# Remainders of h and of the latent weights on VectorE, and another order of the first latent tiles

### What is the reference?

```python
def _rms(x, gain):
    xf = x.astype(jnp.float32)
    y = xf * lax.rsqrt(jnp.mean(xf * xf, axis=-1, keepdims=True) + EPS)
    return (y * gain.astype(jnp.float32)).astype(x.dtype)
...
def _layer(x, c, pos, conv_buf, s0, past_ckv, past_kr, p):
    B = x.shape[0]
    mod = c @ p['w_ada'] + p['b_ada']
    shift, scale, gate = jnp.split(mod, 3, axis=-1)
    h = _rms(x, p['norm_gain']) * (1 + scale[:, None, :]) + shift[:, None, :]
    (qkv_raw, z_a, beta_raw, alpha_raw, q_raw, ckv_raw, kr_raw, z_b, g_a, g_b) = _split_in(h @ p['w_in'])
...
    o_a, conv_new, s_new = _deltanet(qkv_raw, beta_raw, alpha_raw, conv_buf, s0, p)
    o_b, ckv_new, kr_new = _mla(q_raw, ckv_raw, kr_raw, pos, past_ckv, past_kr, p)
    u_a = o_a * jax.nn.silu(z_a)
    u_b = o_b * jax.nn.silu(z_b)
    merged = jax.nn.sigmoid(g_a) * (u_a @ p['w_o_dn']) + jax.nn.sigmoid(g_b) * (u_b @ p['w_o_mla'])
    y = x + gate[:, None, :] * (merged @ p['w_out'])
    return y, conv_new, s_new, ckv_new, kr_new
...
def _mla(q_raw, ckv_raw, kr_raw, pos, past_ckv, past_kr, p):
...
    ckv_new = _rms(ckv_raw, p['kv_norm'])
    kr_new = _rope(_rms(kr_raw, p['k_rope_norm']), pos)
```

### What was edited?

- The list ORDER splits each latent tile from the fourth on into two halves ("L", "Lb"), and puts transposes of finished rows between them.
- Tile 0 uses banks 2 and 3 of PSUM, tile 1 banks 0 and 1.
- ScalarE copies modulation rows earlier in each group; its rounding copy of the latent weights (WLH) goes to GpSimd.
- GpSimd's two subtractions (HL of the odd blocks, WLL) go to VectorE, WLL in single blocks.
- In the last group VectorE makes block 7's scale and bias, and ScalarE block 6's.
- The last group's columns are made after the first tile's matmuls of block 3.

```diff
--- before.py
+++ after.py
@@ -110,9 +110,13 @@
     order = []
     for t in range(NT):
         order.append(("L", t))
+        if t in (4, 5, 6):
+            order.append(("lt", t - 3))
+        if t >= N_EARLY:
+            order.append(("Lb", t))
         if t == N_EARLY:
             order.append(("lt", 0))
-        if t >= N_EARLY:
+        if t >= 6:
             order.append(("lt", t - 2))
     extra = {0: [("lt", 6), ("dec", 0)], 1: [("lt", 7), ("gc", 0)], 2: [("gt", 0)], 5: [("ss", 0)], 6: [("sx", 0)]}
     extra[9] = [("ss", 1)]
@@ -515,7 +519,9 @@
 
     def latent_bank(t):
 
-        return 6 if t == 2 else 2 * (t % 2)
+        if t < N_EARLY:
+            return (2, 0, 6)[t]
+        return 2 * (t % 2)
 
     out_banks = PS[:, 6:8].rearrange("p b (h n) -> p (b h) n", h=H // 2)
 
@@ -733,16 +739,17 @@
         x.then_inc(s_rb, 1)
         pe_mod(pe, 0)
         pe_mod_columns(pe, 0)
+        every = range(N_EARLY)
         for g in range(NGRP):
             if g < 2:
                 pe_mod(pe, g + 1)
                 pe_mod_columns(pe, g + 1)
-            pe_early_L(pe, 2 * g)
+            pe_early_L(pe, 2 * g, every)
             if g == 1:
                 pe_mod(pe, NGRP - 1)
-            pe_early_L(pe, 2 * g + 1)
-            if g == 1:
+                pe_early_L(pe, 3, every[:1])
                 pe_mod_columns(pe, NGRP - 1)
+            pe_early_L(pe, 2 * g + 1, every[1:] if g == 1 else every)
 
     def pe_mod(pe, g):
 
@@ -763,13 +770,13 @@
             x = pe.matmul(PS[:, 4, 8 * g + 2 * j:8 * g + 2 * j + 2], modr[:, j * P:(j + 1) * P], cst[:, K_SEL:K_SEL + 2], start=True, stop=True, skip_group_check=True)
         x.then_inc(s_modT, 1)
 
-    def pe_early_L(pe, k):
-
-        pe.wait_ge(s_wll, k // 2 + 1)
+    def pe_early_L(pe, k, tiles):
+
+        pe.wait_ge(s_wll, k + 1)
         pe.wait_ge((s_hl, s_hlp)[k % 2], k // 2 + 1)
         if k == 0:
             pe.wait_ge(s_xr, KD)
-        for t in range(N_EARLY):
+        for t in tiles:
             for b in range(2):
                 for x, w, first in ((HL, WLH, True), (HH, WLL, False), (HH, WLH, False)):
                     last = pe.matmul(PS[:, latent_bank(t) + b, 0:LB], x[:, k, t * P:(t + 1) * P], w[:, k, LB * b:LB * b + LB],
@@ -777,20 +784,21 @@
             if k == KD - 1:
                 last.then_inc(s_l, 1)
 
-    def pe_L(pe, t):
+    def pe_L(pe, t, b):
         if t < N_EARLY:
             return
         if t == N_EARLY:
             pe.wait_ge(s_hl, N_PARTS)
             pe.wait_ge(s_hlp, N_PARTS)
-        pe.wait_ge(s_lev, 1 if t == 4 else t - 1)
+        if b == 0:
+            pe.wait_ge(s_lev, t - 2 if t <= N_EARLY + 1 else t - 1)
         tok = slice(t * P, (t + 1) * P)
-        for b in range(2):
-            for k in range(KD):
-                for x, w, first in ((HL, WLH, True), (HH, WLL, False), (HH, WLH, False)):
-                    last = pe.matmul(PS[:, 2 * (t % 2) + b, 0:LB], x[:, k, tok], w[:, k, LB * b:LB * b + LB],
-                                     start=(k == 0 and first), stop=(k == KD - 1 and x is HH and w is WLH))
-        last.then_inc(s_l, 1)
+        for k in range(KD):
+            for x, w, first in ((HL, WLH, True), (HH, WLL, False), (HH, WLH, False)):
+                last = pe.matmul(PS[:, latent_bank(t) + b, 0:LB], x[:, k, tok], w[:, k, LB * b:LB * b + LB],
+                                 start=(k == 0 and first), stop=(k == KD - 1 and x is HH and w is WLH))
+        if b:
+            last.then_inc(s_l, 1)
 
     def pe_C(pe, u):
         pe.wait_ge(s_wlo, u + 1)
@@ -1153,7 +1161,9 @@
         pe_start(pe)
         for kind, i in ORDER:
             if kind == "L":
-                pe_L(pe, i)
+                pe_L(pe, i, 0)
+            elif kind == "Lb":
+                pe_L(pe, i, 1)
             elif kind == "C":
                 pe_C(pe, i)
             elif kind == "Q":
@@ -1171,30 +1181,29 @@
             if k >= 2:
                 act.wait_ge(s_ssq, k - 1)
             act.activation(sq[:, k % 2], xT[:, k], ACT.Square).then_inc(s_sq, 1)
-        act.wait_ge(s_ssq, KD)
-        act_latent_hi(act, 0)
+        act_modulation_rows(act, 0)
         for g in range(NGRP):
-            act.wait_ge(s_mod, g + 1)
-            if g:
-                act.wait_ge(s_modT, g)
-            act.activation(modr, PS[:, 5], ACT.Copy).then_inc(s_modr, 1)
             act.wait_ge(s_G, g + 1)
             for n, (lo, hi, _, _) in enumerate(PARTS[g]):
-                for k in (2 * g, 2 * g + 1):
+                for k in range(2 * g, 2 * g + (1 if g == NGRP - 1 else 2)):
                     act.wait_ge(s_xr, k + 1)
                     for own, a0, a1 in ((0, lo, min(hi, SAMPLE_LO)), (1, SAMPLE_LO, hi)):
                         if a1 > a0:
                             x = act.activation(xT[:, k, a0:a1], xT[:, k, a0:a1], ACT.Identity, scale=G[:, k, own:own + 1], bias=mod[:, 0, k, own:own + 1])
                     x.then_inc(s_u, 1)
+                if g == NGRP - 2:
+                    act_modulation_rows(act, g + 1)
                 act.wait_ge(s_hf, g + n + 1)
                 act.activation(HH[:, 2 * g + 1, lo:hi], xT[:, 2 * g + 1, lo:hi], ACT.Copy).then_inc(s_hh, 1)
-            if g + 1 < NGRP:
-                act_latent_hi(act, g + 1)
-
-    def act_latent_hi(act, g):
-
-        act.wait_ge(s_wl[g], 16 if g else 32)
-        act.activation(WLH[:, 2 * g:2 * g + 2], wlraw[:, 2 * g:2 * g + 2], ACT.Copy).then_inc(s_wlh, 1)
+            if g < NGRP - 2:
+                act_modulation_rows(act, g + 1)
+
+    def act_modulation_rows(act, g):
+
+        act.wait_ge(s_mod, g + 1)
+        if g:
+            act.wait_ge(s_modT, g)
+        act.activation(modr, PS[:, 5], ACT.Copy).then_inc(s_modr, 1)
 
     def act_L(act, t):
         b = latent_bank(t)
@@ -1216,7 +1225,7 @@
         if u >= 2:
             act.wait_ge(s_chunk, u - 1)
         else:
-            act.wait_ge(s_wll, NGRP)
+            act.wait_ge(s_wll, KD)
         act.activation(WH[u % 2], raw[u], ACT.Copy).then_inc(s_whi, 1)
 
     def act_silu(act, u):
@@ -1483,12 +1492,21 @@
         dve_modulation(dve, 0)
         for k in range(KD - 2, KD):
             dve.tensor_tensor(quarters(xT[:, k]), quarters(xT[:, k]), PS[:, 0:4, 0:T // 4], ALU.mult).then_inc(s_xr, 1)
+        dve_latent_lo(dve, 0)
+        dve_latent_lo(dve, 1)
         for g in range(NGRP):
-            if g:
-                dve_modulation(dve, g)
+            last = g == NGRP - 1
             for n, (lo, hi, w0, w1) in enumerate(PARTS[g]):
-                for k in (2 * g, 2 * g + 1):
-                    dve.wait_ge(s_u, k + 2 * n + 1)
+                for k in (2 * g + 1, 2 * g) if last else (2 * g, 2 * g + 1):
+                    if not last:
+                        dve.wait_ge(s_u, k + 1)
+                    elif k == 2 * g:
+                        dve.wait_ge(s_u, k + n + 1)
+                    else:
+                        for own, a0, a1 in ((0, lo, min(hi, SAMPLE_LO)), (1, SAMPLE_LO, hi)):
+                            if a1 > a0:
+                                dve.tensor_scalar(xT[:, k, a0:a1], xT[:, k, a0:a1], G[:, k, own:own + 1], mod[:, 0, k, own:own + 1], ALU.mult, ALU.add)
+                        dve.drain()
                     windows = xT[:, k, TQ * w0:TQ * w1].rearrange("p (w n) -> p w n", n=TQ)[:, :, TQ - 3:TQ]
                     x = dve.tensor_tensor(windows, windows, edge_mask[:, w0:w1], ALU.mult)
                     if hi == T:
@@ -1500,6 +1518,24 @@
                 dve.tensor_copy(HH[:, 2 * g, lo:hi], xT[:, 2 * g, lo:hi])
                 dve.drain()
                 dve.tensor_tensor(HL[:, 2 * g, lo:hi], xT[:, 2 * g, lo:hi], HH[:, 2 * g, lo:hi].bitcast(F32), ALU.subtract).then_inc(s_hl, 1)
+                if last and n == 0:
+                    dve_latent_lo(dve, 2 * g)
+                if g < 2:
+                    dve_modulation(dve, g + 1)
+                dve.wait_ge(s_hh, g + n + 1)
+                dve.tensor_tensor(HL[:, 2 * g + 1, lo:hi], xT[:, 2 * g + 1, lo:hi], HH[:, 2 * g + 1, lo:hi].bitcast(F32), ALU.subtract).then_inc(s_hlp, 1)
+                if last and n == 0:
+                    dve_latent_lo(dve, 2 * g + 1)
+            if g == 2:
+                dve_modulation(dve, g + 1)
+            if g < 2:
+                dve_latent_lo(dve, 2 * g + 2)
+                dve_latent_lo(dve, 2 * g + 3)
+
+    def dve_latent_lo(dve, k):
+
+        dve.wait_ge(s_wlh, k // 2 + 1)
+        dve.tensor_tensor(WLL[:, k], wlraw[:, k], WLH[:, k].bitcast(F32), ALU.subtract).then_inc(s_wll, 1)
 
     def dve_modulation(dve, g):
 
@@ -1925,22 +1961,13 @@
 
 
     def pool_start(pool):
-        pool.wait_ge(s_rms, 1)
-        pool_latent_lo(pool, 0)
+        pool.wait_ge(s_ssq, KD)
         for g in range(NGRP):
-            for n, (lo, hi, _, _) in enumerate(PARTS[g]):
-                pool.wait_ge(s_hh, g + n + 1)
```

(10 more changed lines are left out.)

### Where does the old version spend its time?

One profiled execution on the slowest core, in us unless ns is written; L12 is line 12 of the kernel. 1 busy time (PEld: TensorE's weight loads), 2 busy tenths in 40 slices (PEclk: granted clock), 3 DMA queues, 4 the chain that ended last, 5 costly groups with the idle time before them and its releaser, 6 DMA issues.

```text
span 767.5 us, 13737 instructions; the slowest of 8 cores (760.4 to 767.5 us)
## 1 busy us (share of the span) xinstructions
PE 715.2 (93%) x5311; PEld 605.2 (79%) x5311; DVE 451.7 (59%) x1107; ACT 285.6 (37%) x474; POOL 86.6 (11%) x101
## 2 busy tenths in 40 slices
PE   3489899999999999989989999999999999999998
PEld 0158898887887888989979999997777777366997
DVE  0654777666598898578635235565787733556222
ACT  4256333733264244111324532445554434333100
POOL 0165122010011010030000000010221121000000
PEclk9989999999999999999969999999999999999999
DMA  8991223231125365599947331117441120400295
GB/s 258 292 291 59 73 80 114 76 99 47 29 71 131 74 144 129 166 249 270 222 100 221 98 111 56 56 56 247 143 157 41 49 96 1 139 1 1 76 273 174
DMA packets 114224, 95.37 MB, mean 124 GB/s; under 512 B 29472, under 2 KB 106656, under 8 KB 113904
## 3 DMA queue, kind: packets, MB, share of 16 engines
q1 hardware_dynamic: 111424, 84.84, 39.8%
q0 software_dynamic: 2736, 9.67, 3.8%
HBM read 87.52 MB, written 6.97 MB: 123 GB/s over the span
## 4 chain that ended last, share of the span: by engine, by line
PE 72%; DVE 11%; DMA 6%; SPq 3%; issue 3%; ACT 3%; DVEq 2%; ACTq 0%
PE PS L804 20%; PE PS L831 12%; PE PS L1010 7%; PE PS L1148 4%; PE PS L791 4%; DMA region<-in_w_in 2%; PE PS L947 2%; PE PS L951 2%; PE PS L1111 2%; SPq L678 2%; PE PS L1083 2%; PE PS L945 1%; DMA region<-in_w_ada 1%; PE PS L775 1%; PE PS L874 1%
## 5 line engine op out<-in xcount | busy, mean ns | idle before, releaser
L804 PE MATMUL PS<-region,region 128*128 128x512 f32 x768 | 178.0, 391 | 1.2 <-DVE region L1556 1.2
L804 PEld LDWEIGHTS PS<-region,region 128*128 128x128 f32 x768 | 143.1, 188 | 32.7 <-issue 1.7
L831 PE MATMUL PS<-Hq,region 128*128 128x133 f32 (+1 forms) x832 | 106.5, 289 | 3.5 <-DMA region<-in_w_in 3.5
L831 PEld LDWEIGHTS PS<-Hq,region 128*128 128x128 f32 x832 | 102.9, 199 | 4.8 <-DMA region<-in_w_in 4.1
L1010 PE MATMUL PS<-region,region 128*128 128x512 f32 x384 | 92.4, 395 | 3.7 <-DVE region L1807 2.0
L1010 PEld LDWEIGHTS PS<-region,region 128*128 128x128 f32 x384 | 70.6, 188 | 21.7 <-issue 5.3
L1565 DVE SCALAR_TENSOR_TENSOR region<-PS,tab,region 128x1023 f32<-128x1023 f32 (+2 forms) x48 | 61.5, 1282 | 3.6
L1148 PE MATMUL PS<-region,region 128*128 128x133 f32 x384 | 45.3, 277 | 1.3 <-DMA region<-in_w_out 0.8
L1148 PEld LDWEIGHTS PS<-region,region 128*128 128x128 f32 x384 | 44.3, 189 | 1.9 <-DMA region<-in_w_out 1.0
L791 PE MATMUL PS<-region,region 128*128 128x296 f32 x240 | 35.1, 307 | 1.5 <-ACTq L1207 1.5
L2019 POOL TENSOR_TENSOR region<-region,region 128x512 fp32r<-128x512 f32 x16 | 22.9, 1437 | 117.7 <-ACT region L1426 117.7
(11 more groups left out here) (309 smaller groups left out, 1124.4 us busy)
## 6 DMA issues: line engine op xcount, KB each, us to landing
region<-in_w_in SPq DMA_DIRECT2D x19, 1024.0 KB, 7.1
region<-in_w_in SPq DMA_DIRECT2D x26, 512.0 KB, 6.0
region<-in_w_ada SPq DMA_DIRECT2D x16, 512.0 KB, 10.2
region<-in_x SPq DMA_DIRECT2D x8, 512.0 KB, 10.8
region<-scratch_gcum POOLq DMA_DIRECT2D x8, 512.0 KB, 5.2
region<-in_w_ada SPq DMA_DIRECT2D x4, 1024.0 KB, 5.4
region<-scratch_latT SPq DMA_DIRECT2D x16, 256.0 KB, 2.7
region<-in_w_o_dn SPq DMA_DIRECT2D x4, 1024.0 KB, 7.9
```

What stands on the lines that cost most here:

```text
L804: last = pe.matmul(PS[:, 2 * (u % 2) + b], w[u % 2][:, k], x[:, k, 512 * b:512 * b + 512], start=(k == 0 and first), stop=(k == KD - 1 and ...
L831: x = pe.matmul(PS[:, query_bank(n), 0:HQ - lo], w[:, k], Hq[:, k, lo:HQ], start=(k == 0), stop=(k == KD - 1))
```

### How long did it take before?

| | before |
|---|---|
| median of 3 timed runs | 775.0 us (771.12 to 795.65) |
| profiled execution, its own time | 769.41 us |
| its span, slowest core (core 2) | 767.5 us |
| TensorE busy | 715.2 us, 93% |
| VectorE busy | 451.7 us, 59% |
| ScalarE busy | 285.6 us, 37% |
| GpSimd busy | 86.6 us, 11% |
| latent products of the early tiles, L775 | 144 matmuls, 23.0 us |
| latent products of the later tiles, L791 | 240 matmuls, 35.1 us |
| chain of work that ended last | TensorE 72%, VectorE 11%, DMA 6% |

### What was expected?

The first stage was taken as bound by a ring across engines with weight loads as floor, the rest by TensorE. Gains of 4 + 1.5 + 2.6 = 8 us gave likeliest 767 us, with 759 to 775 holding it 8 times in 10.

### Faster or slower?

New time over old: 1.0038, so close to no change.

Measured against the kernel before on the same chips, 20 runs of each, the changed kernel takes 1.0038 times as long, with a 95% interval of 1.0025 to 1.005. The medians are 776.23 us (773.92 to 790.51) and 773.76 us (770.0 to 795.65). So it is slower by about 3 us, where 767 us had been forecast. Some executions of both kernels show a lower granted clock on one die and are some per cent longer; ratios, and the times given for experiments, leave them out.

A forecast was written before the change was run, and what follows sets the result against it.

The forecast's parts named there:

- the rest only shifts: Everything outside the first stage and latent tiles, some 650 us: bound by TensorE, only shifting, perhaps losing a little at later loads.
- Tiles 3 to 7: Latent tiles: turned banks remove 1.46 us before tile 3, transposes within tiles remove 2.59 us before the second transpose.
- The first stage: Modulation matmuls, columns, first three latent tiles: fewer GpSimd holds on VectorE and earlier modulation rows make it 4 us shorter.
- The clock stretch of 0.59: Stretch around the first stage at granted clock 0.59, costing about 2.2 us on 18 matmuls; it may go.
- The way it could end slower: VectorE's moved 10.8 us come in series ahead of the matmuls and GpSimd's copies hold VectorE: near 778 us.

### Why was the prediction wrong?

The forecast was 767 us, 8 us of gain in a part that ends before the convolution units; measured is a loss of 3 us, 776.23 us (ratio 1.0038, 1.0025 to 1.005).

**The main cause is the new order of the transposes in ORDER, and the step that failed is "the rest only shifts".** The list is walked by four engines. Moving tile 3's transposes behind the start of tile 6 suits TensorE, but on GpSimd it puts their store behind the output stores of tile 6, which wait for VectorE, and on ScalarE it puts two copies, the second waiting for the first one's store to land, ahead of the read of tile 7. Tile 7 is read about 10 us after TensorE made it, its norm ends late on VectorE, the remainder of unit 1's weights stands behind that norm, and TensorE waits 6.0 us and then runs unit 1 at a lowered granted clock (0.80 in that stretch), 13.7 us for what takes 11.2. In all the convolution units take 8.3 us longer, where the forecast put the rest at nothing. With the order of these stores on GpSimd alone put back in the changed kernel the units took 203.1 us and not 206.8 (ratio 1.0004), and that order alone, put into the old kernel, made them 5.5 us longer; ScalarE's part is read from the traces and was not run alone. With only the list, the halved tiles and the banks changed in the old kernel the ratio was the same 1.0038; with the old list in the changed kernel the units took 198.8 us again, as before; and with the old list and only tile 1's transposes inside tile 4 the changed kernel ran at 0.994 (0.9902 to 0.9979).

**Tiles 3 to 7, a gain of 1.5 + 2.6 = 4.1 us: right in size, in part by luck.** From the last early matmul to unit 0 the changed kernel takes 4.3 us less in the mean. The wait of 1.46 us before tile 3 went on every core. That before the second transposes went from 2.5 us in the mean to 0.66 us, and not to nothing; together this is 3.3 us. The kernel before also lost 0.8 us in the mean that the forecast didn't count: right behind that wait, on four of its eight cores, the 48 matmuls of tile 4 took 8.0 to 8.3 us and not 6.8 us, at a granted clock of 0.57 to 0.67 between 86 and 90 us, and the changed kernel shows 1.00 there on all eight. The two terms of the forecast aren't separate, either. With the banks turned and the transposes outside the tiles, the wait for the second transposes grew from 2.59 to 3.90 us, and nothing was gained; with tile 1's transposes inside tile 4 the same stretch was 2.5 us shorter than in the kernel before. No run had the transposes inside and the banks as they were.

**The first stage, a gain of 4 us: mechanism right, size wrong, 1.4 us measured.** GpSimd's two-operand products did hold VectorE. But the forecast took the 2.73 us of one G (a product of 4 columns, 0.16 us when nothing holds it) on one core for three rounds. On the eight cores of the kernel before the three took 1.2, 1.6 and 0.8 us in the mean, and the wait of 2.13 us before a set of columns was there on three cores only (1.6 to 2.1 us); the other five had 0.72 us, as all have now. The last modulation matmuls start at 59.0 us in the mean, no sooner than the 58.2 us before: in both kernels every core waits 1.9 to 5.4 us for w_ada at about 40 us, and TensorE has little idle time from there on. At the last group two cores of the changed kernel wait for w_ada once more, 0.69 and 1.10 us; the forecast had that block landing near 56 us, and on these two it landed at 57.3 and 58.7 us. Only what comes after got shorter, from 17.1 to 15.0 us up to the last early matmul: the wait before the last columns, 1.0 us in the mean, is gone, and the last 72 early matmuls take 10.0 us on every core.

**The clock stretch of 0.59, worth 2.2 us: it went, but it was worth about 0.9 us in the mean.** The forecast read it on one core. There 18 matmuls took 4.8 us and not 2.7. On three other cores the last 72 early matmuls took 11.6 to 12.4 us and not 10.1, at a granted clock of 0.76 to 0.88 between 61 and 75 us; the remaining four lost nothing in either place. In the changed kernel none did. Between about 44 and 56 us some cores of both kernels ran slower, 5.2 to 7.9 us for the same 36 matmuls, with a mean of 5.7 us before and 6.0 us after.

**The way it could end slower: the right sign, the wrong reason.** It named the 10.8 us of products moved to VectorE. They are not the cause: the loss is there in full without them, and that 778 us lies near the measured time is chance. GpSimd's new copies can hold VectorE's operations too, at little cost: on every core the first of the four held one operation of 256 columns, which took some 1.24 us and not 0.29 to 0.43.

The sum by what was measured: -1.4 (first stage), -4.3 (tiles), +8.3 (units) is +2.6 us at the end of the units; the up-projections of the latents add 0.6 us, and the time is about 3 us longer.

On the hold between the two engines the Trainium skill, SBUF — State Buffer, SBUF: two separate sides, says that the port pair they share is an exclusive lock, which a VectorE instruction with two SBUF inputs contends for and the later one waits for whole. The traces agree: G, started 0.02 us after a GpSimd product, ended with it. How much of such a hold reached TensorE is another matter: of the first stage's 4 us that the forecast expected, 1.4 us came.

### What carries over to other kernels?

When one list orders several in-order engines, a move made for one of them must be read on each of the others: for every item that changes place, ask what stands ahead of it there and what that waits for, above all a store behind a wait, or two items in a row of which the second needs the first one's transfer landed. Follow the gained time to the next place where data from the slow side is needed; in the kernel before the remainder of unit 1's weights was ready 2.8 us before its use, and TensorE was to come there 5.7 us sooner. And before a wait, or a stretch of lower clock, is given a price, look for it on the other cores.

### What did the runs show that was not expected?

A wait of 6 us costs TensorE 8.3 us. After it the same 48 matmuls took 12.6 to 14.0 us instead of 11.2 on all eight cores, and even the 2.7 to 2.9 us of wait in the old kernel with GpSimd's one swap were followed by 12.5 to 14.1 us, again on all eight. In the kernel before, with no wait over 0.3 us before units 0 to 2, all eight cores took 11.2 us; behind its wait of 2.5 to 2.6 us in the latent tiles four of eight ran slower. That the wait causes the lower clock isn't shown apart from this coincidence.

The up-projections of the latents (L1018, L1010 before) take 106.9 or 107.0 us from first to last on every core of the changed kernel and 106.3 or 106.4 us on every core before. With the list, halves and banks alone they took 106.3 or 106.4 us again; with the moved work and the old list 107.0 us on every core, and with tile 1's transposes inside tile 4 as well 107.0 us on seven cores and 108.7 us on the eighth. Why work moved at 60 us should cost 0.6 us at 600 us stays open.
